# Taking the experts' column groups in pairs in a two-layer transformer trunk with a mixture of experts

**Trace summary.** One profiled execution on the slowest core, in us unless ns is written; L12 is line 12 of the kernel. 1 busy time (PEld: TensorE's weight loads), 2 busy tenths in 40 slices (PEclk: granted clock), 3 DMA queues, 4 the chain that ended last, 5 costly groups with the idle time before them and its releaser, 6 DMA issues.

```text
span 1574.1 us, 20980 instructions
## 1 busy us (share of the span) xinstructions
PE 1560.8 (99%) x7294; PEld 1290.3 (82%) x7294; DVE 1229.3 (78%) x1188; ACT 1064.3 (68%) x1124; POOL 102.0 (6%) x93
## 2 busy tenths in 40 slices
PE   9999999999999999999999999999999999999997
PEld 7888888888888888888888888888888888888886
DVE  6654864554665487989888888888898898888997
ACT  7566554444657656777777777777777777777776
POOL 0000000000000001992000000000000000000200
PEclk9999999999999999999999999999999999999999
DMA  9854455555543354999999999999999999999993
GB/s 357 306 192 131 151 203 187 187 187 187 187 164 133 116 208 162 382 424 398 376 386 372 376 375 375 380 376 368 390 377 372 384 376 377 382 374 373 422 392 152
DMA packets 75216, 472.81 MB, mean 300 GB/s; under 512 B 9201, under 2 KB 15089, under 8 KB 20513
## 3 DMA queue, kind: packets, MB, share of 16 engines
q1 hardware_dynamic: 72512, 462.80, 77.3%
q0 software_dynamic: 2512, 9.12, 1.5%
q10 hardware_dynamic: 144, 0.26, 0.0%
HBM read 459.57 MB, written 12.58 MB: 300 GB/s over the span
## 4 chain that ended last, share of the span: by engine, by line
PE 96%; ACT 1%; DVE 1%; DMA 1%; issue 1%; SPq 0%; DVEq 0%; ACTq 0%
PE bank L531 30%; PE bank L533 29%; PE bank L532 29%; PE bank L741 2%; PE bank L612 1%; PE bank L634 1%; PE bank L566 1%; ACT w_hi L984 1%; PE bank L622 1%; DMA raw_ring<-in_w_dense 1%; DVE w_lo L1328 1%; PE bank L596 0%; PE bank L869 0%; SPq L361 0%; DVE gates L1430 0%
## 5 line engine op out<-in xcount | busy, mean ns | idle before, releaser
L1328 DVE TENSOR_TENSOR w_lo<-raw_ring,w_hi 128x2048 fp32r<-128x2048 f32 x426 | 974.7, 2292 | 200.8 <-ACT w_hi L984 190.1
L984 ACT CAST w_hi<-raw_ring 128x2048 fp32r<-128x2048 f32 x427 | 816.7, 1913 | 131.2 <-PE bank L533 127.5
L531 PE MATMUL bank<-w_hi,xg_hi 128*128 128x512 f32 x888 | 357.1, 402 | 0.1
L533 PE MATMUL bank<-w_hi,xg_lo 128*128 128x512 f32 x888 | 347.6, 391 | 0.0
L532 PE MATMUL bank<-w_lo,xg_hi 128*128 128x512 f32 x888 | 345.6, 389 | 0.0
L531 PE MATMUL bank<-w_hi,t_hi 128*128 128x512 f32 x672 | 269.9, 402 | 2.5 <-DVE t_lo L1363 0.8
L532 PE MATMUL bank<-w_lo,t_hi 128*128 128x512 f32 x672 | 262.0, 390 | 0.0
L533 PE MATMUL bank<-w_hi,t_lo 128*128 128x512 f32 x672 | 262.0, 390 | 0.0
L531 PE MATMUL bank<-w_hi,aT_hi 128*128 128x512 f32 x536 | 210.2, 392 | 0.6
L533 PE MATMUL bank<-w_hi,aT_lo 128*128 128x512 f32 x536 | 208.7, 389 | 0.0
L532 PE MATMUL bank<-w_lo,aT_hi 128*128 128x512 f32 x536 | 208.7, 389 | 0.0
(11 more groups left out here) (197 smaller groups left out, 900.9 us busy)
## 6 DMA issues: line engine op xcount, KB each, us to landing
raw_ring<-in_w_moe SPq DMA_DIRECT2D x336, 1024.0 KB, 7.1
raw_ring<-in_w_dense SPq DMA_DIRECT2D x91, 1024.0 KB, 4.9
h_rows<-kT SPq DMA_DIRECT2D x22, 256.0 KB, 7.0
gates<-h_rows SPq DMA_DIRECT2D x7, 512.0 KB, 7.6
y_rows<-gates POOLq DMA_DIRECT2D x7, 512.0 KB, 8.6
raw_ring<-in_w_dense SPq DMA_DIRECT2D x8, 256.0 KB, 6.9
gates<-in_x_T SPq DMA_DIRECT2D x2, 512.0 KB, 5.8
xs<-in_x SPq DMA_DIRECT2D x2, 512.0 KB, 10.5
```

The source lines that it names most:

```text
L531: pe.matmul(to, l_hi, r_hi, start=first, stop=False)
L533: return pe.matmul(to, l_lo, r_hi, start=False, stop=last)
L984: act.copy(w_hi[:, u % SPLIT, :], raw_ring[:, u % RAW, :]).then_inc(s_hi, 1)
L1328: dve.tensor_tensor(w_lo[:, s, :], raw_ring[:, u % RAW, :], w_hi[:, s, :].bitcast(F32), ALU.subtract).then_inc(s_lo, 1)
```

**Timings so far.**

| what | before |
| --- | --- |
| median of 3 runs | 1575.45 us (1575.35 to 1575.61) |
| profiled execution | 1576.05 us, its span 1574.1 us |
| PE busy, share of the span | 1560.8 us, 99% |
| PEld (weight loads) | 1290.3 us, 82% |
| DVE (VectorE) | 1229.3 us, 78% |
| ACT (ScalarE) | 1064.3 us, 68% |
| granted TensorE clock, mean | 0.999 |
| 800 to 1000 us: PE, DVE, ACT busy | 199.82, 178.80, 151.82 us of 200 |
| 800 to 1000 us: DMA share, GB/s | 0.98, 377 |

**Computes.**

```python
D_FF_EXPERT = 3584
...
def swiglu(h, w_gate, w_up, w_down):
    a = jnp.einsum('btd,df->btf', h, w_gate)
    u = jnp.einsum('btd,df->btf', h, w_up)
    return jnp.einsum('btf,fd->btd', jax.nn.silu(a) * u, w_down)

def moe_swiglu(h, w_router, w_gate, w_up, w_down):
    logits = jnp.einsum('btd,de->bte', h, w_router, preferred_element_type=jnp.float32)
    top_val, top_idx = lax.top_k(logits, TOP_K)
    top_w = jax.nn.softmax(top_val, axis=-1)
    combine = jnp.sum(jax.nn.one_hot(top_idx, N_EXPERTS, dtype=jnp.float32)
                      * top_w[..., None], axis=-2).astype(h.dtype)
    out = jnp.zeros_like(h)
    for e in range(N_EXPERTS):
        out = out + combine[..., e:e + 1] * swiglu(h, w_gate[e], w_up[e], w_down[e])
    return out
```

**Patch.** The stream of an expert is ordered anew: four gate/up units of two groups, then the two down units of the pair before. The four transposes of a pair's activations stand together, ahead of the fourth gate/up unit, and go to bank 6; one rounding and one subtraction of 512 columns then serve the pair. `keep_output` comes after the next pair's third split. In the first and last items VectorE's further work stands between the splits of a pair, most of it after the second `times_up`. The ends of the items are arranged to match: the last two downs are taken in column halves. The counts of products, transposes and weight bytes stay as they were.

```diff
@@ -869,18 +863,55 @@
...
-            def first_group(i, j):
-                pe.wait_ge(s_gal, i * 2 + 1)
-                group(MOE_U0 + j, moe_unit(i, 0), 0, 1, acc1, xg_hi, xg_lo, ff0(i), 0, False, (s_gal, i * 2 + 2))
-
-            def second_group(i, kept=None):
-
-                gate_up(MOE_U0 + 2, 0, 1, 1, xg_hi, xg_lo, moe_unit(i, 3))
-                act_transpose(0, 1, ff0(i) + 1)
-                gate_up(MOE_U0 + 3, 1, 1, 1, xg_hi, xg_lo, moe_unit(i, 4))
+            def turn_acts(pars):
+
+                for par in pars:
+                    for f in range(2):
+                        last = pe.transpose(bank[6][:, (2 * par + f) * P:(2 * par + f + 1) * P],
+                                            act_tok[:, par, 0, f * P:(f + 1) * P], ident[:])
+                last.then_inc(s_at, 1)
+
+            def half_down(u, par, at, ch, first=False, stop=False):
+
+                for f in range(2):
+                    a = (2 * par + f) * P
+                    last = product(bank[2 + ch][:], aT_hi[:, at, a:a + P], aT_lo[:, at, a:a + P],
+                                   *tile(u, 2 * f + ch), first and f == 0, stop and f == 1)
+                return last
+
+            def pair_downs(u, value, first, stop, between=None):
+
+                for par in range(2):
+                    pe.wait_ge(s_lo, value + par + 1)
+                    half_down(u + par, par, 1, 0, first and par == 0, stop and par == 1)
+                    if par and between is not None:
+                        between()
+                    half_down(u + par, par, 1, 1, first and par == 0, stop and par == 1).then_inc(s_used, 1)
+
+            def pair_ups(u, value, parts=None, between=None):
+
+                if parts is not None:
+                    pe.wait_ge(s_gal, parts + 1)
+                gate_up(u, 0, 0, 1, xg_hi, xg_lo, value + 1)
+                if parts is not None:
+                    pe.wait_ge(s_gal, parts + 2)
+                gate_up(u + 1, 1, 0, 1, xg_hi, xg_lo, value + 2)
+                gate_up(u + 2, 0, 1, 1, xg_hi, xg_lo, value + 3)
+                if between is not None:
+                    between()
+                gate_up(u + 3, 1, 1, 1, xg_hi, xg_lo, value + 4)
+
+            def pair(j, value, acts, turned, first=False, stop=False, pars=(0, 1), parts=None, kept=None, rows=None, between=None):
+
+                pe.wait_ge(s_act, acts)
+                pair_ups(MOE_U0 + j, value, parts, lambda: turn_acts(pars))
+                if rows is not None:
+                    turn_rows(rows)
                 if kept is not None:
                     pe.wait_ge(s_yrow, kept)
-                down(MOE_U0 + 4, 0, 1, acc1, ff0(i) + 1, moe_unit(i, 5), True, False)
+                pe.wait_ge(s_atl, turned)
+                pair_downs(MOE_U0 + j + 4, value + 4, first, stop, between)
+
...
+            def further_pairs(i):
+
+                with pe.Fori(0, PAIRS - 3) as n:
+                    pair(4 + RAW, n * RAW + moe_unit(i, 4 + RAW), n * 2 + (ff0(i) + 4), n + (turns0(i) + 2))
+
+            def last_pair(i, **more):
+
+                j = 4 + RAW * (PAIRS - 2)
+                pair(j, moe_unit(i, j), ff0(i) + EXPERT_G - 2, turns0(i) + PAIRS - 1, **more)
+
+            def next_pair(i):
+
+                pair(LAST, moe_unit(i, LAST), ff0(i + 1), turns0(i + 1), stop=True, parts=i * 2 + 2)
...
+            def last_acts(i):
...
+                turn_acts((0, 1))
...
+            def last_downs(i):
+
+                u = MOE_U0 + LAST
+                pe.wait_ge(s_atl, turns0(i + 1))
+                pe.wait_ge(s_lo, moe_unit(i, LAST + 1))
+                half_down(u, 0, 0, 0)
+                pe.wait_ge(s_lo_half, i - (SENT - 1))
+                half_down(u + 1, 1, 0, 0, stop=True).then_inc(s_half, 1)
+                half_down(u, 0, 0, 1)
+                pe.wait_ge(s_lo, moe_unit(i, ITEM_UNITS))
+                half_down(u + 1, 1, 0, 1, stop=True).then_inc(s_used, 2)
...
@@ -1156,20 +1186,15 @@
...
+            def round_acts(at, ready):
+
+                act.wait_ge(s_at, ready)
+                act.copy(aT_hi[:, at, :], bank[6][:]).then_inc(s_ath, 1)
+
+            def pair_turn(split_at, uval, turned, rows=None, final=False):
+
+                split_at(3)
+                silu(0, 1, uval + 2)
+                split_at(4)
+                round_acts(1, turned)
+                split_at(5)
+                silu(1, 1, uval + 4)
+                if rows is not None:
+                    round_gathered(rows)
+                split_at(6)
+                split_at(7)
+                if not final:
+                    split_at(8)
...
             def middle(i, sent=False):
-                turn(lambda j: split_at(i, 2 + j), 1, 1, 1, moe_unit(i, 2), ff0(i) + 1)
+                pair_turn(lambda j: split_at(i, 4 + j), moe_unit(i, 4), turns0(i) + 1)
                 if not sent:
...
-                     rows=i + 1 if sent else None)
+                    weigh_slots(i)
+                with act.Fori(0, PAIRS - 3) as n:
+                    pair_turn(lambda j: split_at(i, 4 + RAW + j, n), n * RAW + moe_unit(i, 4 + RAW), n + (turns0(i) + 2))
+                at = 4 + RAW * (PAIRS - 2)
+                pair_turn(lambda j: split_at(i, at + j), moe_unit(i, at), turns0(i) + PAIRS - 1,
+                          rows=i + 1 if sent else None, final=not sent)
...
             def keep_output(i):
-                act.wait_ge(s_used, moe_unit(i, ITEM_UNITS + 2))
+                act.wait_ge(s_used, moe_unit(i, ITEM_UNITS + 4))
...
+            def next_pair(i):
+
+                pair_turn(lambda j: split_at(i, LAST + j), moe_unit(i, LAST), turns0(i + 1))
+                keep_output(i)
...
+            def split_acts(at, ready):
+
+                dve.wait_ge(s_ath, ready)
+                dve.tensor_tensor(aT_lo[:, at, :], bank[6][:], aT_hi[:, at, :].bitcast(F32), ALU.subtract).then_inc(s_atl, 1)
+
+            def pair_turn(split_at, done, turned, rows=None, final=False, between=None, later=None):
+
+                split_at(3)
+                split_at(4)
+                split_acts(1, turned)
+                times_up(0, 1, done + 1)
+                if between is not None:
+                    between()
+                split_at(5)
+                times_up(1, 1, done + 2)
+                if later is not None:
+                    later()
+                if rows is not None:
+                    split_gathered(rows)
+                split_at(6)
+                if not final:
+                    split_at(7)
+                    split_at(8)
...
             def first_middle():
 
-                turn(lambda j: split_at(0, 2 + j), 1, 1, 1, ff0(0) + 1, between=weigh_choices)
-                turn(lambda j: split_at(0, 5 + j), 1, 0, 1, ff0(0) + 2, between=lambda: normed_rows(0))
-                turn(lambda j: split_at(0, 8 + j), 1, 1, 1, ff0(0) + 3, between=lambda: normed_rows(1))
-                with dve.Fori(1, EXPERT_G // 2 - 2) as pair:
-                    for q in range(2):
-                        v = 5 + 3 * q
-                        turn(lambda j: split_at(0, v + j, pair), 1, q, 1, pair * 2 + (ff0(0) + (2 + q)))
-                turn(lambda j: split_at(0, TAIL - 3 + j), 1, 0, 1, ff0(0) + (EXPERT_G - 2))
-                turn(lambda j: split_at(0, TAIL + j), 1, 1, 1, ff0(0) + (EXPERT_G - 1), rows=1)
...
+                pair_at(0, 1, later=weigh_choices)
+                pair_at(0, 2, later=lambda: normed_rows(0))
+                pair_at(0, 3, later=lambda: normed_rows(1))
+                pairs_from(0, 4)
+                pair_at(0, PAIRS - 1, rows=1)
+
...
+            def sent_middle():
+
+                pair_at(SENT, 1, between=load_count)
+                mark_slots(SENT)
+                pair_at(SENT, 2)
+                for n in range(2 * TB):
+                    pair_at(SENT, 3 + n, final=3 + n == PAIRS - 1,
+                            between=lambda: add_row(n // TB, n % TB, 0), later=lambda: add_row(n // TB, n % TB, 1))
...
+            def finish(i):
+
+                split_acts(0, turns0(i + 1))
                 split_half(i, 0)
-                split_act(1, 1, ff0(i + 1))
                 split_half(i, 1)
+                split_output(i)
+                add_output(i)
...
     for e in range(N_EXP):
-        _ffn_stream(out[e], wg[e], wu[e], wd[e], EXPERT_G)
+        u = 0
+        for p in range(PAIRS):
+            for g in (2 * p, 2 * p + 1):
+                out[e, u], out[e, u + 1] = _gate_up(wg[e], wu[e], 0, g), _gate_up(wg[e], wu[e], 1, g)
+                u += 2
+            for g in (2 * p - 2, 2 * p - 1) if p else ():
+                out[e, u] = _down(wd[e], g)
+                u += 1
+        out[e, u], out[e, u + 1] = _down(wd[e], EXPERT_G - 2), _down(wd[e], EXPERT_G - 1)
```

More of the change, by code:

```diff
@@ L53 @@
 ITEMS = N_EXP + OVER
[L54 removed]
+PAIRS = EXPERT_G // 2
+LAST = ITEM_UNITS - 2
 SENT = N_EXP - 1
@@ L409, in turns_from @@
```

(155 more changed lines are left out.)

71 lines of the change are left out of this document (28 added, 43 removed).

**After the run.** New time over old: 1.0019, so close to no change.

The changed kernel takes 1579.12 us (median of 12 runs, 1577.71 to 1580.12); the kernel before, on the same chip, 1575.55 us (12 runs, 1575.19 to 1576.63). The ratio is 1.0019, with a 95% interval of 1.0012 to 1.0026: 3.6 us slower, small but clear of noise.

The account below looks back on a forecast made before the run. The prediction took TensorE to bound the experts' stage; about 3 us of savings against 4 us of added stalls were called no real change, 1575.8 us, between 1571.3 and 1580.3 us.

Parts of the forecast that it names:

- TensorE bounds the stage: In the experts' stage TensorE runs product behind product, their number is unchanged, so only what stands between products can move the time.
- Fewer changes between products and transposes: In the pairs of groups, 56 fewer changes between products and transposes, some 0.02 us each, were to save 1 to 2 us.
- The first down of an item no longer waits for the output copy: At item boundaries, ScalarE's copy no longer delays the first down: 0.2 us saved seven times, about 1.5 us.
- The steady pairs have 0.2 to 0.3 us of slack, and hold: Around a pair's fourth and fifth splits, VectorE's crowded work leaves 0.2 to 0.3 us of slack, enough without further work.
- The strongest way to a slower end: The steady pairs lack that slack: a stall of 0.1 us in each of 56 pairs brings 1581 us.
- Additions of rows in the last item: In each of four pairs, two additions of 0.744 us on VectorE stall about 0.6 us, 2.5 us in all.
- the late last activations: At the new end, both groups' activations are turned late, which may add 0.5 us.
- 1 us for the like in the first item: VectorE's further work between splits in the first item was to stall the pairs there by 1 us in all.

**Why the prediction was right in its range and wrong in a step.**

The prediction was 1575.8 us, between 1571.3 and 1580.3, most likely within 0.2% of before. The measured 1579.1 us lies in the range, 3.3 us above the value expected, and the kernel became 0.19% slower. Its own terms, 3 us saved and 4 us added to 1575.45, give 1576.5 and not 1575.8. That the end is near is in part luck: the savings were 1.5 us larger than said and the late starts 2.6 us larger, and the two errors offset each other in part.

The main cause of the measured outcome: TensorE loses 6.6 us in late starts in the first and the last item, more than the 4.5 us that the new order gains over all items; that is 2.1 us of the 3.6 in the two profiled executions, and a clock that fell after one of these waits is the likely rest. With the two sources of these starts taken away (one wait cut in two, VectorE's further work put where it idles) the kernel takes 1571.9 us, 7.2 less than the changed kernel and 3.8 less than the one before, at a ratio of 0.9975 (0.9966 to 0.9985).

- *TensorE bounds the stage, and only what stands between products can move the time.* Right: its busy time changed by 1.7 us of 1560, and what moved is seen in the distances of products. In part of the runs the clock stretched the products as well (the last point).
- *Fewer changes between products and transposes: 1 to 2 us.* Right. With a pair's transposes taken two by two again the kernel took 1580.2 us, 1.1 more, and an undisturbed pair 16.85 us instead of 16.815, which makes 2.0 over 56 pairs. A change costs 0.035 us, where the rows gave 0.02 and the estimate went above that.
- *The first down of an item no longer waits for the output copy: 1.5 us.* The mechanism was right, the size too small. It was read at the last of the seven boundaries, where the copy does cost 0.2 us; at the six others it costs twice that. In the kernel before with the copy alone moved, an item took 118.85 us instead of 119.24, 0.39 less, and the seven boundaries together 2.5 us less. What held TensorE was not the banks' release but VectorE's work for that down (its low part and the activations' split), which stood behind a rounding that stood behind the copy.
- *The steady pairs have 0.2 to 0.3 us of slack, and hold.* Right: in an undisturbed pair of the changed kernel no product starts late, VectorE idles 0.43 to 0.70 us ahead of a split, and six items take 118.60 us each. The strongest way to a slower end, 0.1 us in each of 56 pairs, did not come.
- *Additions of rows in the last item 2.5 us, the late last activations 0.5.* Right in kind, 2.15 instead of 3 in all: three pairs start late and not four, by 0.30 to 0.44 us and a restart of 0.1 each (1.5 us), and the last downs cost 0.7, of which the additions make a part: with them moved these downs were 0.24 us late instead of 0.58.
- *"1 us for the like in the first item".* This step failed. The like (the choices' weights and the normed rows, behind the second activation product) costs 0.89, 0.49 and 0.49 us in three pairs, 2.2 with the restarts. And a wait was overlooked: a pair's first unit waits for the activations of both groups of the pair before. Elsewhere two down units stand between them; in the first item the first pair follows straight on, and TensorE is idle for 2.0 us, 2.3 us lost with the restart. Together the first item loses 4.4 us where 1 was expected. With that wait cut in two the kernel took 1575.8 us, 3.35 less than the changed kernel; with VectorE's further work moved instead, 1574.8.
- *What no term held: the clock.* In an execution profiled with that idle time of 2.0 us (of the kernel with VectorE's further work moved and the wait kept) the granted clock then fell to 0.50 (1.2 GHz) for about 3 us, at a cost of 1.6 us. In the profiled execution of the changed kernel it stayed at 2.4 GHz. Its times lie in two groups with middles 1.3 us apart, and the upper group all but went with the wait; that the clock is what parts them is inferred from this, not seen in it. The Trainium skill, "TensorE: Matmul & The Clock Gate", Part 1, says that products of 512 columns start 426.7 ns apart while the array runs at 1.2 GHz; the trace agrees, with 0.43 us.

The sum of the profiled executions: late starts 6.6 us, less 4.5 gained (2.5 by the copy at seven boundaries and 2.0 by the transposes of 56 pairs), less 0.5 of waits for activations that the kernel before had in its own first item, leaves 1.6 us. They differ by 2.1, so 0.5 us is not accounted for. The medians differ by 3.6; the rest is that most of the changed kernel's runs lie in the upper group.

**What to carry to other kernels.**

A new order for a loop is priced in its steady state and then, apart, at its first and last turn: look there at each wait that the steady state hides behind units which the first turn has not got, and at what a buffer really needs (here the bank of the first group, not of both). On an engine with little slack, work of the edge turns belongs ahead of the instruction for which the engine would wait anyway, not behind the last one that others wait for; here the same instructions cost 4.3 us of late starts in one place and 0.7 in the other. And where the times of a kernel fall into two groups, look for an idle time of TensorE of some microseconds and for the granted clock behind it.

**What the runs showed of the hardware.**

- An idle time of TensorE of 2.0 us between dense stretches was followed by half the clock for about 3 us in one profiled execution, and by none in two others with the same idle time (the changed kernel and the one with the transposes apart). So a wait of 2 us cost 2.3 us or about 3.9, from one execution to the next. One of 2.7 us, in the kernel before with its output copy moved, was followed by half the clock too.
- After a late start of 0.2 us or more the first product lasts about 0.50 instead of 0.39 us and the second starts about 0.33 instead of 0.227 us later, 0.1 us on top of the wait, at full clock.
- A gather on the software queue took 14.0 us from issue to landing while the weights' stream moved some 400 GB/s, 13.5 us in the kernel before and 14.1 in the changed one, and a transfer of 512 KB on that queue 8.5 to 10.5 us. In the kernel before with its output copy moved the last gather landed 3.2 us too late for its reader in the execution that was profiled (1578.7 us). The other ten, from 1572.7 to 1576.5 us, were not profiled; that they scatter for the same reason is not shown.
